# Eighteen loads open instead of fourteen in the late weight stream, and two ScalarE and VectorE orders changed

## The chip, the cores and the metric

The kernel runs on the eight NeuronCores of one Trainium2 chip, one program on all of them with other data on each. The metric is device time in microseconds (us) of the slowest core.

## What is computed

One decoder block over 1024 tokens of width 1024, in float32. Cut to what matters here:

```python
h = rmsnorm(x, norm1_g); proj = h @ w_in                 # aq ak av gq gk gv gr glr ga gb
attn_out = dilated_attention_mixer(aq, ak, av)           # 12 heads of 128, three dilations
o_gla = silu(gr) * rmsnorm(gla_chunked(gq, gk, gv, log_a), gla_norm_g)   # 4 heads
mix = sigmoid(ga) * (attn_out @ w_branch_a) + sigmoid(gb) * (o_gla @ w_branch_b)
x = x + mix @ w_out
g, u = split(rmsnorm(x, norm2_g) @ w_ffn_in)             # hidden width 2816
x = x + (silu(g) * u) @ w_ffn_down
return rmsnorm(x, norm_f_g)
```

## The kernel before

Each core makes the output of 128 tokens, every fourth one of its half of the sequence, and reads every weight that this needs. The weights come as one stream of 170 **units** of 128x1024 floats (512 KB), in the order of `PLAN`. Eight of them (`x`, in the middle) are blocks of the tokens instead. Each unit goes through four hands:

- SyncE's queue issues the load of unit n into `raw[RAW[n]]` (L433), once TensorE is through with unit `BEFORE_LOAD[n]` (the count `multiplied`). That is the unit which last used the buffer, or unit n - `LANDINGS`, whichever is later; there is a landing semaphore for each n modulo `LANDINGS`.
- ScalarE rounds it to the fp32r type into `wbuf[WHI[n]]` (L1043, `round_until`), once it has landed and TensorE is through with unit `BEFORE_ROUND[n]`, the last user of that tile.
- VectorE subtracts the rounded tile from the raw one and leaves the low part in the raw tile's place (L1371, `split_until`).
- TensorE multiplies both parts, in three products for one float32 product: low part, high part, high part times the low part of the other operand (L549 to L551 for most units, L1006 to L1008 for those of the last weight, L917 and L930 for `x` and `wv`).

So a unit holds one load buffer from its load to its last product, and one rounded tile from its rounding to the same point. `buffer_plan` hands the buffers out ahead of time. From unit 60 (`LATE`, the first `x`) twelve more 4 KB buffers are free (`LATE_BUFFERS`): five are used for loads, seven for rounded tiles. With the nine load buffers held by then that makes fourteen loads and twelve rounded tiles; from unit 79 (`LATEST`) two more tiles make fourteen of each. The late buffers may be filled once the decayed scores of all four heads of linear attention are ready (`at_ready`), as they lie over tiles used until then.

Every engine has one queue in an order that is written out by hand. Between two steps of other work, `round_until(n)` and `split_until(n)` do all units up to n, and `ahead(name, lead)` all up to `lead` units past the last one of `name`. What stands behind them in the queue has to wait for them.

Two places matter here. **The last head's scores**: during units `ga0` (52 to 55) and `ga1` (56 to 59), `round_scores(3)` on ScalarE (L1215, L1219) and `keep_causal(3)` and `split_scores(3)` on VectorE (L1656 to L1662, L1668, L1673) make the scores of head 3, after TensorE's last products for them (L837, behind the first unit of `ga0`). **The feed-forward part** begins at unit 104: steps f = 0 to 10 with four units `in{f}` and two units `down{f}` each. TensorE's order from f = 2 is in{f}, two transposes (L606), down{f-2}, then a last part with down9 and down10. ScalarE's SiLU of step f (L1331) and VectorE's product (L1804) stand between roundings and splits of later units:

```python
for f in range(FFN_STEPS + 1):
    if f < FFN_STEPS:
        ahead(f"in{f}", FFN_AHEAD if f < FFN_STEPS - 1 else 2)
        group_done(act, f"in{f}")
    ...
    if f == FFN_STEPS - 1:
        round_until(LAST[f"down{f - 1}"])
```

`FFN_AHEAD` is 4. After the last product come the residual sum (L1773), the last norm and the store.

Of the kernel before, what the change touches and what calls it, by code (L numbers as in the profile page):

```python
# [55 lines left out]
FFN_STEPS = FFN // 256  # L56
# [10 lines left out]
FFN_AHEAD = 4  # L67
# [37 lines left out]
UNITS = len(PLAN)  # L105
FIRST = {}
LAST = {}
# [9 lines left out]
             160, 164, 168, 172, 176, 180, 36, 40, 44, 48, 196, 200, 68, 76)  # L117
OWN_BUFFERS, BORROWED, HALF_BUFFERS, SCORE_BUFFERS = range(12), range(12, 20), range(20, 22), range(22, 26)
LATE_BUFFERS, LATEST_BUFFERS = range(26, 38), range(38, 40)
LANDINGS = 14  # L120
ROUNDED_FIRST, ROUNDED_MID = 8, 5
BORROWED_UNTIL = FIRST["v2"]
HALF_FROM = FIRST["q0"]
# [4 lines left out]
def buffer_plan():  # L128

    free = {b: -1 for b in (*OWN_BUFFERS, *BORROWED)}  # L130
    to_load = {*range(ROUNDED_FIRST, len(OWN_BUFFERS)), *BORROWED}
    to_round = {*range(ROUNDED_FIRST)}
    raw_of, whi_of, before_load, before_round = [], [], [], []
    for n in range(UNITS):
        if n == BORROWED_UNTIL:
            to_load -= {*BORROWED}
            to_load |= {*range(ROUNDED_MID, ROUNDED_FIRST)}
            to_round -= {*range(ROUNDED_MID, ROUNDED_FIRST)}
        if n == HALF_FROM:
            free.update({b: LAST["v2"] for b in HALF_BUFFERS})  # L140
            to_load |= {*HALF_BUFFERS}
        if n == SCORES_FROM:
            free.update({b: 0 for b in SCORE_BUFFERS})
            to_load |= {*SCORE_BUFFERS}
        if n == SCORES_UNTIL:
            to_load -= {*SCORE_BUFFERS}
        if n == LATE:
            free.update({b: LATE - 1 for b in LATE_BUFFERS})
            to_load |= {*LATE_BUFFERS[:5]}
            to_round |= {*LATE_BUFFERS[5:]}  # L150
        if n == LATEST:
            free.update({b: LATEST - 1 for b in LATEST_BUFFERS})
            to_round |= {*LATEST_BUFFERS}
        raw = min(to_load, key=lambda b: (free[b], b))
        whi = min(to_round, key=lambda b: (free[b], b))
        raw_of.append(raw)
        whi_of.append(whi)
        before_load.append(max(free[raw], n - LANDINGS))
        before_round.append(free[whi])
        free[raw] = free[whi] = n  # L160
    return raw_of, whi_of, before_load, before_round


RAW, WHI, BEFORE_LOAD, BEFORE_ROUND = buffer_plan()
LAST_BORROWER = max(n for n in range(UNITS) if {RAW[n], WHI[n]} & {*BORROWED})
LAST_IN_SCORES = max(n for n in range(UNITS) if RAW[n] in SCORE_BUFFERS)
FIRST_LATE_LOADS = {RAW.index(b) for b in LATE_BUFFERS[:5]}
FIRST_LATE_ROUNDS = {WHI.index(b) for b in LATE_BUFFERS[5:]}


XT_AFTER = [FIRST["k2"] + 2 * k for k in range(KC)]
# [14 lines left out]
def block_program(nc):  # L186
# [25 lines left out]
    with ExitStack() as ctx:  # L212
# [139 lines left out]

        loaded = [sem(f"loaded{s}") for s in range(LANDINGS)]
        rounded, split, multiplied = (sem(n) for n in ("rounded", "split", "multiplied"))
# [668 lines left out]
        def _(act):  # L1023
# [10 lines left out]
            def round_until(n):  # L1034

                while sent[0] <= min(n, UNITS - 1):
                    u = sent[0]
                    if BEFORE_ROUND[u] >= 0:
                        act.wait_ge(multiplied, BEFORE_ROUND[u] + 1)
                    if u in FIRST_LATE_ROUNDS:  # L1040
                        act.wait_ge(at_ready, 2 * HEADS)
                    act.wait_ge(loaded[u % LANDINGS], 16 * (u // LANDINGS + 1))
                    act.activation(rounded_or_low[WHI[u]][:, :], raw[RAW[u]][:, :], ACT.Copy).then_inc(rounded, 1)  # L1043
                    sent[0] += 1

            def ahead(name, lead=AHEAD):
                round_until(LAST[name] + lead)
# [212 lines left out]
            output_gate(0)  # L1260
            round_until(FIRST["ga0"] + 3)
            output_gate(1)
            round_until(FIRST["ga1"] + 2)
            round_scores(3)

            def branch_gate(name, n, b, dst, signal):
# [55 lines left out]
            root_of(rstd2, rstd2, root2)  # L1322
            for f in range(FFN_STEPS + 1):
                if f < FFN_STEPS:
                    ahead(f"in{f}", FFN_AHEAD if f < FFN_STEPS - 1 else 2)
                    group_done(act, f"in{f}")
                    if f >= 2:
                        act.wait_ge(hidden_ready, f - 1)
                    if f == 0:
                        act.wait_ge(rstd2_ready, 1)  # L1330
                    act.activation(silu_g[f % 2][:, :], ps[:, f % 2, 0:256], ACT.Silu, scale=rstd2).then_inc(silu_ready, 1)  # L1331
                if f >= 1:
                    g = f - 1
                    act.wait_ge(hid_turned, g + 1)
                    if g >= 2:
                        group_done(act, f"down{g - 2}")
                    act.activation(hid_hi[g % 2][:, :, :], ps[:, 2 + g % 2, 0:256].rearrange("p (c q) -> p c q", c=2),
                                   ACT.Copy).then_inc(hid_rounded, 1)
                if f == FFN_STEPS - 1:
                    round_until(LAST[f"down{f - 1}"])  # L1340
                elif f == FFN_STEPS:
                    round_until(UNITS - 1)
            root_table(3)
# [10 lines left out]
        def _(dve):  # L1354
# [11 lines left out]
            def split_until(n):  # L1366

                while sent[0] <= min(n, UNITS - 1):
                    u = sent[0]
                    dve.wait_ge(rounded, u + 1)  # L1370
                    dve.tensor_tensor(rounded_or_low[RAW[u]][:, :], raw[RAW[u]][:, :],  # L1371
                                      rounded_or_low[WHI[u]][:, :].bitcast(F32), ALU.subtract).then_inc(split, 1)
                    sent[0] += 1

            def ahead(name, lead=AHEAD):
                split_until(LAST[name] + lead)
# [337 lines left out]
            split_scores(2)  # L1714
            split_until(FIRST["ga0"] - 1)
            decay_keys(3)
            split_until(FIRST["ga1"] + 1)
            keep_causal(3)
            split_scores(3)

            for c in range(KC):
# [75 lines left out]
            dve.wait_ge(rstd2_ready, 1)  # L1797
            for f in range(FFN_STEPS + 1):
                if f < FFN_STEPS:
                    ahead(f"in{f}", FFN_AHEAD if f < FFN_STEPS - 1 else 2)  # L1800
                    dve.wait_ge(silu_ready, f + 1)
                    if f >= 2:
                        dve.wait_ge(hid_turned, f - 1)
                    dve.scalar_tensor_tensor(hidden[f % 2][:, :], ps[:, f % 2, 256:HALF], rstd2, silu_g[f % 2][:, :],  # L1804
                                             ALU.mult, ALU.mult).then_inc(hidden_ready, 1)
                if f >= 1:
                    g = f - 1
                    dve.wait_ge(hid_rounded, g + 1)
                    dve.tensor_tensor(hid_lo[g % 2][:, :, :], ps[:, 2 + g % 2, 0:256].rearrange("p (c q) -> p c q", c=2),
                                      hid_hi[g % 2][:, :, :].bitcast(F32), ALU.subtract).then_inc(hid_ready, 1)  # L1810
                if f == FFN_STEPS - 1:
                    split_until(LAST[f"down{f - 1}"])
                elif f == FFN_STEPS:
                    split_until(UNITS - 1)
            for n in range(2):
# [132 lines left out]
```

## Time and profile before

| | us |
|---|---|
| median of 3 runs | 453.48 |
| the three runs | 470.1, 453.48, 435.82 |
| the profiled execution | 438.49 |
| its slowest core (core 2), first to last instruction | 436.7 |
| its core 0 | 436.2 |
| its fastest core (core 1) | 433.9 |

The profiled execution lasted 1.8 us longer than the span of its slowest core. All times within the trace are counted from that core's first instruction. A time on core 0 is counted from core 0's own.

### The profile page before, as it was taken

Reading aid. Unit: us, or ns where it says so; the run is one execution under the profiler, and the core shown is the slowest. Engines: PE = TensorE matmul, PEld = TensorE weight load, DVE = VectorE, ACT = ScalarE, POOL = GpSimd, SP = SyncE. Lnnn points to the kernel's source line nnn. Section 1 sums busy time; section 2 is a strip of 40 time slices with the busy share of each in tenths; the row PEclk is TensorE's granted clock in tenths of the full one; section 3 lists DMA queues with packets and bytes.
Section 4 is the critical chain, followed back from the end, with each engine's and each line's share of the span. In section 5 each row is a group of like instructions: output and inputs, shape, how many; then the busy total and the mean of one; then the engine's idle time right before and its main releaser. Section 6 shows DMA issues by size and latency. Waiting matters only on the chain.

```text
span 436.7 us, 5893 instructions; the slowest of 8 cores (433.9 to 436.7 us)
## 1 busy us (share of the span) xinstructions
PE 415.9 (95%) x2210; PEld 345.9 (79%) x2210; DVE 338.8 (78%) x454; ACT 285.2 (65%) x400; POOL 17.6 (4%) x36
## 2 busy tenths in 40 slices
PE   2989999999999999999999999999999999999994
PEld 2968998896978778878887798898887788888763
DVE  2579889865559596788957678955999999888795
ACT  4665768648824186366758667547677978776774
POOL 1100000000200000100300002000000000000000
PEclk9999999999999999999999999999999999999999
DMA  7999999995622100104939999987999999999971
GB/s 201 253 337 326 341 292 277 302 328 154 230 86 66 50 6 2 30 2 133 296 68 331 335 318 330 314 248 195 293 324 325 348 317 326 322 341 330 305 283 48
DMA packets 29083, 102.75 MB, mean 235 GB/s; under 512 B 3584, under 2 KB 3712, under 8 KB 29056
## 3 DMA queue, kind: packets, MB, share of 16 engines
q1 hardware_dynamic: 27216, 96.62, 69.7%
q10 hardware_dynamic: 1152, 4.19, 3.0%
q0 software_dynamic: 688, 1.58, 1.3%
q8 instruction: 17, 0.28, 0.3%
q14 instruction: 10, 0.08, 0.1%
HBM read 101.85 MB, written 0.52 MB: 234 GB/s over the span
## 4 chain that ended last, share of the span: by engine, by line
PE 77%; DMA 7%; DVE 7%; ACT 5%; SPq 2%; issue 1%; ACTq 0%
PE ps L595 18%; PE ps L917 8%; PE ps L549 8%; PE ps L551 8%; PE ps L550 8%; DMA raw<-wstream 7%; DVE wbuf L1371 4%; PE ps L572 3%; PE ps L574 3%; PE ps L573 3%; PE ps L930 2%; PE ps L606 2%; PE ps L1006 2%; ACT wbuf L1043 2%; PE ps L1008 2%; PE ps L1007 2%
## 5 line engine op out<-in xcount | busy, mean ns | idle before, releaser
L1371 DVE TENSOR_TENSOR wbuf<-raw,wbuf 128x1024 fp32r<-128x1024 f32 x170 | 203.3, 1235 | 31.1 <-ACT wbuf L1043 30.5
L1043 ACT ACTIVATE wbuf<-raw 128x1024 fp32r<-128x1024 f32 x170 | 171.9, 1055 | 37.3 <-DMA raw<-wstream 29.5
L549 PE MATMUL ps<-wbuf,h_hi 128*128 128x512 f32 x168 | 67.6, 402 | 2.0 <-DVE wbuf L1371 1.6
L551 PE MATMUL ps<-wbuf,h_lo 128*128 128x512 f32 x168 | 65.6, 390 | 0.0
L550 PE MATMUL ps<-wbuf,h_hi 128*128 128x512 f32 x168 | 65.6, 390 | 0.0
L595 PE MATMUL ps<-ht_hi,wbuf 128*128 128x512 f32 (+3 forms) x256 | 60.0, 356 | 0.0
L595 PEld LDWEIGHTS ps<-ht_hi,wbuf 128*128 128x128 f32 x256 | 44.3, 188 | 6.7
L549 PEld LDWEIGHTS ps<-wbuf,h_hi 128*128 128x128 f32 x168 | 31.6, 188 | 12.2 <-DVE wbuf L1371 4.4
L595 PE MATMUL ps<-ht_lo,wbuf 128*128 128x512 f32 (+3 forms) x128 | 37.1, 371 | 0.0
L551 PEld LDWEIGHTS ps<-wbuf,h_lo 128*128 128x128 f32 x168 | 31.5, 188 | 6.9
L550 PEld LDWEIGHTS ps<-wbuf,h_hi 128*128 128x128 f32 x168 | 31.6, 188 | 5.7
L917 PE MATMUL ps<-at_hi,wbuf 128*128 128x512 f32 (+3 forms) x128 | 34.0, 356 | 0.0
L917 PEld LDWEIGHTS ps<-at_hi,wbuf 128*128 128x128 f32 x128 | 22.8, 188 | 3.4
L595 PEld LDWEIGHTS ps<-ht_lo,wbuf 128*128 128x128 f32 x128 | 21.7, 189 | 4.0 <-issue 1.5
L917 PE MATMUL ps<-at_lo,wbuf 128*128 128x512 f32 (+1 forms) x64 | 22.4, 350 | 0.0
L1278 ACT ACTIVATE ah_hi<-ps,vecs 128x512 fp32r<-128x512 f32 x8 | 5.5, 688 | 23.0 <-PE ps L917 23.0
L1006 PE MATMUL ps<-wbuf,hid_hi 128*128 128x512 f32 x44 | 18.1, 411 | 0.0
L641 PE MATMUL ps<-h_hi,wbuf 128*128 128x256 f32 x64 | 9.4, 302 | 8.6 <-ACT wbuf L1043 8.6
L1008 PE MATMUL ps<-wbuf,hid_lo 128*128 128x512 f32 x44 | 17.3, 393 | 0.0
L1007 PE MATMUL ps<-wbuf,hid_hi 128*128 128x512 f32 x44 | 17.2, 391 | 0.0
L1724 DVE SCALAR_TENSOR_TENSOR ah_lo<-ps,vecs,ah_hi 128x512 fp32r<-128x512 f32 x8 | 6.0, 750 | 14.1 <-ACT ah_hi L1278 14.1
L1104 ACT ACTIVATE p<-p,stats 128x256 f32<-128x256 f32 x12 | 6.0, 498 | 16.0 <-DVE stats L1441 16.0
(246 smaller groups left out, 687.2 us busy)
## 6 DMA issues: line engine op xcount, KB each, us to landing
raw<-wstream SPq DMA_DIRECT2D x162, 512.0 KB, 10.7
xt_raw<-xt SPq DMA_DIRECT2D x8, 512.0 KB, 16.3
x_all<-xtok ACTq DMA_DIRECT2D x8, 512.0 KB, 6.5
raw<-xblk SPq DMA_DIRECT2D x8, 512.0 KB, 8.7
x_raw<-x3t SPq DMA_DIRECT2D x4, 256.0 KB, 7.8
x<-xtok SPq DMA_DIRECT2D x1, 512.0 KB, 7.6
gain_sb<-gain SPq DMA_DIRECT2D x1, 512.0 KB, 8.2
gainf_sb<-gainf SPq DMA_DIRECT2D x1, 512.0 KB, 9.7
```

The lines of the kernel that those rows point to most:

```text
L549: pe.matmul(dst, x_hi[:, k, :], w_lo[:, kk, :], start=first, stop=False)
L550: pe.matmul(dst, x_hi[:, k, :], w_hi[:, kk, :], start=False, stop=False)
L551: mm = pe.matmul(dst, x_lo[:, k, :], w_hi[:, kk, :], start=False, stop=last)
L572: pe.matmul(bank(b), x_hi(k, t), w_lo[:, kk, :], start=(k == 0), stop=False)
L573: pe.matmul(bank(b), x_hi(k, t), w_hi[:, kk, :], start=False, stop=False)
L595: mm = pe.matmul(flat[:, at:at + m], a[:, kk, cols], x(k, at - h * width, m), start=at // HALF not in opened, stop=(k == KC - 1 and a is w ...
L917: mm = pe.matmul(dst[:, :, q:P], a[:, t, :], s[:, :, t, q:P], start=(t == 0 and s is at_lo), stop=(t == KC - 1 and a is x_lo), skip_group_ ...
L1006: pe.matmul(bank(4 + half), x_hi, w_lo[:, kk, :], start=first, stop=False)
L1007: pe.matmul(bank(4 + half), x_hi, w_hi[:, kk, :], start=False, stop=False)
L1008: mm = pe.matmul(bank(4 + half), x_lo, w_hi[:, kk, :], start=False, stop=last)
L1043: act.activation(rounded_or_low[WHI[u]][:, :], raw[RAW[u]][:, :], ACT.Copy).then_inc(rounded, 1)
L1371: dve.tensor_tensor(rounded_or_low[RAW[u]][:, :], raw[RAW[u]][:, :], rounded_or_low[WHI[u]][:, :].bitcast(F32), ALU.subtract).then_inc(spl ...
```

## The change

The late stream gets four more loads and four fewer rounded tiles: of the twelve buffers that come free at unit 60, nine now take loads and three rounded tiles. Load n waits for unit n - 18 at the latest. From unit 60 there are eight rounded tiles, and from unit 79 ten. ScalarE and VectorE do the last head's scores earlier in their queues. In the last feed-forward step they go four units past `in10` instead of two before its SiLU, and one unit further after it.

```diff
-LANDINGS = 14
+LANDINGS = 18
+LATE_LOADS = 9
...
-            to_load |= {*LATE_BUFFERS[:5]}
-            to_round |= {*LATE_BUFFERS[5:]}
+            to_load |= {*LATE_BUFFERS[:LATE_LOADS]}
+            to_round |= {*LATE_BUFFERS[LATE_LOADS:]}
...
-FIRST_LATE_LOADS = {RAW.index(b) for b in LATE_BUFFERS[:5]}
-FIRST_LATE_ROUNDS = {WHI.index(b) for b in LATE_BUFFERS[5:]}
+FIRST_LATE_LOADS = {RAW.index(b) for b in LATE_BUFFERS[:LATE_LOADS]}
+FIRST_LATE_ROUNDS = {WHI.index(b) for b in LATE_BUFFERS[LATE_LOADS:]}
...
-            round_until(FIRST["ga1"] + 2)
+            round_until(FIRST["ga1"])
             round_scores(3)
...
-                    ahead(f"in{f}", FFN_AHEAD if f < FFN_STEPS - 1 else 2)
+                    ahead(f"in{f}", FFN_AHEAD)
...
-                    round_until(LAST[f"down{f - 1}"])
+                    round_until(UNITS - 2)
...
-            split_until(FIRST["ga1"] + 1)
+            split_until(LAST["ga0"])
             keep_causal(3)
+            split_until(FIRST["ga1"])
             split_scores(3)
```

VectorE's two lines in the feed-forward part change in the same way as ScalarE's. Line numbers of the changed kernel are one higher than before, and two higher at VectorE's end.

SyncE's queue, the loads of units 73 to 78. The number behind `raw` is the buffer's; the last number is the program's own. Before:

```order
L433 DMA raw30_83<-wstream 128x1024
L433 DMA raw6_59<-wstream 128x1024
L433 DMA raw7_60<-xblk 128x1024
L433 DMA raw8_61<-wstream 128x1024
L433 DMA raw9_62<-wstream 128x1024
L433 DMA raw10_63<-wstream 128x1024
```

After:

```order
L434 DMA raw30_83<-wstream 128x1024
L434 DMA raw31_84<-wstream 128x1024
L434 DMA raw32_85<-xblk 128x1024
L434 DMA raw33_86<-wstream 128x1024
L434 DMA raw34_87<-wstream 128x1024
L434 DMA raw6_59<-wstream 128x1024
```

Units 74 to 77 now go to four buffers of their own (31 to 34), so that buffer 6, which unit 60 used, is needed again at unit 78 instead of unit 74. The same distance, 18 instead of 14, holds for every later unit.

ScalarE's queue at the last head's scores, from unit 55 (the last of `ga0`) on. Before:

```order
L1043 ACTIVATE wbuf2_95<-raw11_64 128x1024
L1043 ACTIVATE wbuf3_96<-raw20_73 128x1024
L1043 ACTIVATE wbuf4_97<-raw21_74 128x1024
L1215 ACTIVATE at_hi_139<-ps,stats_167 128x128 x4
L1219 ACTIVATE at_hi_139<-at_own_187,stats_167 128x128 x4
L1269 ACT_TABLE_LOAD
L1269 ACTIVATE sig_a_199<-ps,stats_167 128x512
L1043 ACTIVATE wbuf0_93<-raw5_58 128x1024
```

After:

```order
L1044 ACTIVATE wbuf2_95<-raw11_64 128x1024
L1216 ACTIVATE at_hi_139<-ps,stats_167 128x128 x4
L1220 ACTIVATE at_hi_139<-at_own_187,stats_167 128x128 x4
L1044 ACTIVATE wbuf3_96<-raw20_73 128x1024
L1044 ACTIVATE wbuf4_97<-raw21_74 128x1024
L1270 ACT_TABLE_LOAD
L1270 ACTIVATE sig_a_199<-ps,stats_167 128x512
L1044 ACTIVATE wbuf0_93<-raw5_58 128x1024
```

The first row is the rounding of unit 56, the first of `ga1`. The scores moved ahead of units 57 and 58; the gate's table load, the gate and unit 59 stay behind all of them. VectorE's queue changes alike: `keep_causal(3)` stands ahead of the split of unit 56, `split_scores(3)` right behind it, and the split of unit 57 follows.

ScalarE's queue in the last feed-forward step, from the rounding of unit 162 on. Before:

```order
L1043 ACTIVATE wbuf34_127<-raw20_73 128x1024
L1043 ACTIVATE wbuf35_128<-raw21_74 128x1024
L1331 ACTIVATE silu_g0_219<-ps,stats_167 128x256
L1337 ACTIVATE hid_hi1_224<-ps 128x256
L1043 ACTIVATE wbuf36_129<-raw5_58 128x1024
L1043 ACTIVATE wbuf37_130<-raw26_79 128x1024
L1337 ACTIVATE hid_hi0_223<-ps 128x256
L1043 ACTIVATE wbuf1_94<-raw27_80 128x1024
L1043 ACTIVATE wbuf2_95<-raw28_81 128x1024
```

After:

```order
L1044 ACTIVATE wbuf1_94<-raw31_84 128x1024
L1044 ACTIVATE wbuf2_95<-raw32_85 128x1024
L1044 ACTIVATE wbuf3_96<-raw33_86 128x1024
L1044 ACTIVATE wbuf38_131<-raw34_87 128x1024
L1332 ACTIVATE silu_g0_219<-ps,stats_167 128x256
L1338 ACTIVATE hid_hi1_224<-ps 128x256
L1044 ACTIVATE wbuf39_132<-raw6_59 128x1024
L1338 ACTIVATE hid_hi0_223<-ps 128x256
L1044 ACTIVATE wbuf4_97<-raw7_60 128x1024
```

The rows before begin with units 164 and 165, those after too. The SiLU of step 10 now stands behind units 166 and 167 (both halves of down9), and unit 168 ahead of the last `hid_hi`.

## Rows read from the trace of the kernel before

**Rows 1.** The page: the span and the engines' busy times.

```profile
span 436.7 us, 5893 instructions; the slowest of 8 cores (433.9 to 436.7 us)
...
PE 415.9 (95%) x2210; PEld 345.9 (79%) x2210; DVE 338.8 (78%) x454; ACT 285.2 (65%) x400; POOL 17.6 (4%) x36
```

**Rows 2.** All cores: span and mean granted TensorE clock.

```profile
core 0: 436.2 us, clock 0.997
...
core 2: 436.7 us, clock 0.999
```

**Rows 3.** Core 0 by windows: length, engines' busy us, PEclk, DMA share, GB/s.

```profile
280.00:290.00 10.00, 10.00 (x55) 8.73 (x54) 8.30 (x9) 7.13 (x8) 0.00 (x0) 1.00 0.87 288
290.00:300.00 10.00, 10.00 (x58) 8.89 (x57) 4.86 (x5) 3.16 (x4) 0.00 (x0) 1.00 0.75 245
300.00:310.00 10.00, 9.82 (x61) 8.62 (x60) 6.18 (x11) 7.92 (x19) 0.00 (x0) 1.00 0.74 213
310.00:350.00 40.00, 39.37 (x179) 31.23 (x179) 38.90 (x44) 31.58 (x41) 0.00 (x0) 1.00 0.99 330
350.00:400.00 50.00, 50.00 (x227) 41.19 (x226) 45.66 (x49) 37.76 (x46) 0.00 (x0) 1.00 1.00 329
400.00:425.00 25.00, 24.73 (x107) 18.52 (x107) 21.06 (x22) 18.60 (x23) 0.00 (x0) 1.00 0.93 305
```

**Rows 4.** Load buffers on core 0, window 280 to 300, then 400 to 408.

```profile
DMA to landing us min/median/max: 4.2/5.8/7.2
...
DMA to landing us min/median/max: 16.6/17.1/17.2
```

**Rows 5.** Core 0, the chain that ended last: start us, us, what.

```profile
385.42 0.23 PE ps L551
...
393.83 0.23 PE ps L551
...
397.06 15.99 DMA raw<-wstream
...
420.22 0.23 PE ps L551
...
428.32 0.24 PE ps L1008
```

**Rows 6.** Core 2, the same chain.

```profile
393.34 0.23 PE ps L551
...
420.92 0.23 PE ps L551
...
428.75 0.25 PE ps L1008
```

**Rows 7.** Core 0, last head's scores, ScalarE in order of time.

```profile
234.53 1.06 ACT L1043 ACTIVATE wbuf<-raw 128x1024 fp32r<-128x1024 f32 x1 [0.50 <-PE ps L551]
235.49 1.12 ACT L1215 ACTIVATE at_hi<-ps,stats 128x128 fp32r<-128x128 f32 x4
...
237.79 1.28 ACT L1269 ACT_TABLE_LOAD   x1
...
239.67 3.89 ACT L1043 ACTIVATE wbuf<-raw 128x1024 fp32r<-128x1024 f32 x4
```

**Rows 8.** The same place, VectorE.

```profile
235.20 0.74 DVE L1656 COPY_PREDICATED at_own<-gla_mask,ps 128x512 f32<-128x512 int32 x1
...
238.87 1.22 DVE L1371 TENSOR_TENSOR wbuf<-raw,wbuf 128x1024 fp32r<-128x1024 f32 x1
240.75 4.63 DVE L1371 TENSOR_TENSOR wbuf<-raw,wbuf 128x1024 fp32r<-128x1024 f32 x4 [0.67 <-ACT wbuf L1043]
```

**Rows 9.** The same place, TensorE.

```profile
232.27 0.75 PE L837 MATMUL ps<-q_pair,k_end 128*128 128x96 f32 x6
...
240.14 0.50 PE L549 MATMUL ps<-wbuf,h_hi 128*128 128x512 f32 x1 [0.19 <-DVE wbuf L1371]
...
242.03 0.50 PE L549 MATMUL ps<-wbuf,h_hi 128*128 128x512 f32 x1 [0.24 <-DVE wbuf L1371]
```

More of the change, by code:

```diff
@@ L1799, in _ @@
                 if f < FFN_STEPS:
-                    ahead(f"in{f}", FFN_AHEAD if f < FFN_STEPS - 1 else 2)
+                    ahead(f"in{f}", FFN_AHEAD)
                     dve.wait_ge(silu_ready, f + 1)
@@ L1811, in _ @@
                 if f == FFN_STEPS - 1:
-                    split_until(LAST[f"down{f - 1}"])
+                    split_until(UNITS - 2)
                 elif f == FFN_STEPS:
```

## The prediction, made before the changed kernel ran

> **What bounds the kernel now.** The page comes first: TensorE is busy in 415.9 of 436.7 us [rows 1], at a granted clock of at least 0.997 on the two cores that matter here, so at its upper level of 2.4 GHz [rows 2]. A change that adds and removes no work can win only what TensorE waits, or lose by making it wait. So I looked at both places of the change for the waits of TensorE, on core 0 (436.2 us) and on core 2 (436.7 us, the slowest), because the slowest core sets the time.
>
> The chain of core 0 shows TensorE's own pace in the feed-forward part. The last L551 of in6 starts at 385.42 and that of in7 at 393.83, 8.41 us later, for six units and two transposes [rows 5]. So a unit takes 1.36 us and the transposes some 0.25: 6 x 1.36 + 0.25 = 8.41. From in7 to in10 are three such steps, 25.23 us, but L551 of in10 starts at 420.22, after 26.39: **1.16 us lost**. From there to the last L1008 of the first half of down10 TensorE has two transposes, down8, again two, down9 and one unit, 2 x 2.97 + 1.36 = 7.30. The chain has 428.32 - 420.22 = 8.10: **0.80 lost**. Together 1.96 us on core 0. The same subtraction on core 2 gives 27.58 - 25.23 = 2.35 and 7.83 - 7.30 = 0.53, 2.88 us [rows 6]. After that the profile's own chain goes through the residual sum and the norm, which the change doesn't touch.
>
> What TensorE waits for there is the load stream: the chain has a piece of 15.99 us of one load, from 397.06 [rows 5]. Over the whole part the load of unit n is issued when unit n - 14 has been multiplied. That gives it 14 x 8.41/6 = 19.6 us until TensorE wants unit n done. Rounding takes 1.06 [rows 7], the split 1.22 [rows 8], and the product 1.36 plus about 0.9 of start and hand-over, my estimate: some 4.6 in all. So 15.0 us are left for issue to landing. In 280 to 300 the median of that is 5.8, in 400 to 408 it is 17.1 [rows 4]. The overrun, 17.1 - 15.0 = 2.1 us, is the 1.96 that TensorE loses. The queue grows since a step of six units wants 6 x 0.524 MB in 8.41 us, 374 GB/s, while the stream brings 329 with its DMA share at 1.00 [rows 3]: 1.60 us a unit against 1.40. The part lives on a store of loaded units, and the store runs dry at about 400.
>
> **The change: four more loads.** The store is filled where TensorE is slower than the stream. In 280 to 310 core 0 has DMA shares of 0.87, 0.75 and 0.74 [rows 3], 6.4 us of DMA time not used because the load waited for unit n - 14. By bytes, 288, 245 and 213 GB/s against 329 leave 7.5 us. With n - 18, four more units may come, 4 x 1.60 = 6.4 us. So the landings of the whole feed-forward part come about 6.4 us earlier. The allowance rises to 18 x 1.40 - 4.6 = 20.6; the issue moves 4 x 1.40 = 5.6 earlier, so that issue to landing at the end is 17.1 + 5.6 - 6.4 = 16.3. It is under the allowance by 4 us: TensorE waits no more. **-1.96 on core 0, -2.88 on core 2.** It takes only 2 to 3 of the 6.4 us. This saves nothing ahead of 350: in 310 to 350 it is VectorE that is full, 38.90 of 40 us [rows 3], with the loads in time. The issues themselves only move within SyncE's queue, ahead of nothing but other loads; the three constants loaded behind unit 68 keep their place, as units up to 73 wait for what they waited for.
>
> **The change: four fewer rounded tiles.** Between units 60 and 79 the rounding of n now waits for unit n - 8, later for n - 10. In the feed-forward part ScalarE at SiLU f - 1 has behind it the last unit of in{f-1}, and then rounds at most ten units past it, which is what ten tiles hold; nothing waits. At `x` 4 to 7 some roundings do wait now, for instance the last `wv` for `x` 5. Behind them stand `ah_hi` and what follows, but there the engines have most room: ScalarE is busy in 3.16 and VectorE in 4.86 of the 10 us from 290 [rows 3]. A rounding put between costs 1.06, and TensorE asks for its `ah` a whole `x` block later. I take 0. Bounds: no gain, as a tile less helps nobody; a loss of at most 1.06 once on TensorE's path.
>
> **The change: the last head's scores.** The last products for them start at 232.27 and last 0.75, so they could be rounded from 233.1 [rows 9]. They are at 235.49 [rows 7], since ScalarE takes two units first. TensorE doesn't wait for the scores. It waits for the splits of units 58 and 59, before 240.14 and before 242.03 [rows 9], 0.4 and 0.5 us against its pace. In the new order both engines start the scores at 233.1. ScalarE needs 2.30 for them (235.49 to 237.79) and 2.0 for units 57 and 58: it comes to the table load at about 237.5 in place of 237.79, and to unit 59 at 239.4 in place of 239.67 [rows 7]. VectorE masks, splits unit 56 and the scores (1.1, 1.2, 2.3), and is at unit 57 by 237.7, at 58 by 238.9, at 59 by 240.5 in place of 240.75 [rows 8]. The split of 57 is now ready only at 238.9, where TensorE wants it at 238.4: a new wait of about 0.8 with hand-over. What follows is then ready, and unit 59 starts at 241.8 to 241.9 in place of 242.03. Gain **0.2** on core 0. On core 2, where unit 58 is now waited for longer, I estimate 0.6. Bounds: -0.9, both waits gone, and +0.8, the new wait without the gain.
>
> **The change: the last step.** With `in10` + 4, units 166 and 167 are rounded and split ahead of SiLU 10 instead of behind it. If they are there, it costs nothing, since ScalarE has 2 x 1.06 us to do either way and 12.4 us to spare in 350 to 400 [rows 3]. It keeps unit 168 from waiting behind `hid_hi` of step 10, which may win a tenth or two; I count 0. If they are not there, it costs; that is the second rival.
>
> **Sum.** Core 0: 436.2 - 1.96 - 0.2 = 434.0. Core 2: 436.7 - 2.9 - 0.6 = 433.2. The slowest falls from 436.7 to 434.0, and with the 1.8 us around the span the profiled execution of 438.49 becomes **435.8 us**, 0.6% less. A measurement of this kernel can tell about 2% from no change, so this is within it. The three runs shown lie at 470.1, 453.48 and 435.82; the profiled one is near the lowest of them, and nothing in its trace accounts for the other two. A median of a few runs of the changed kernel may therefore stand near 436 or, like the one shown, near 453.5 - 2.7 = 450.8.
>
> **Rivals.** (1) **Nothing changes**: the stream is the limit everywhere and the holes of 280 to 310 can't be filled, or the new order gives back the little. For it: in 310 to 400 the share is 0.99 to 1.00 [rows 3]. Against it: the holes are holes of the issue, with issue to landing at its shortest there, 5.8 us [rows 4]. Time 438.5.
>
> (2) **SiLU 10 held up, slower than before.** ScalarE's queue now has the rounding of unit 167 ahead of SiLU 10, and VectorE's its split ahead of `hidden`. At present these stand behind the SiLU. In a stream that brings a unit in 1.60 us, with TensorE some 4.6 us behind each landing, unit 167 lands 4 x 1.60 - 4.6 = 1.8 us after in10, whose last unit is 163, is done. If the landings don't move, SiLU 10 waits for that, for the rounding of 1.06, and `hidden` for the split of 1.22 and itself (some 0.5): 4.6 us. Of these 2.7 are hidden by down8, which leaves 1.8 or so on the path of down9. That gives 438.5 - 0.2 + 1.8 = 440.1. The point is how much earlier the landings come. As in10 is then done up to 2.9 us earlier too, it begins to cost below 1.8 + 2.9 = 4.7 us; I expect 6.4. What speaks for it is that the cores take from one another: while core 0's holes are filled, so are the others', and each then brings less than 329 GB/s.
>
> The Trainium skill (HBM Reference, Specifications (TRN2)) has this as a rule: two cores share one memory domain, about 358 GB/s each when both stream, near 425 alone. By that rule a core's hole is partly its neighbour's gain, and filling it would move the landings by less than 6.4 us, towards this rival's 440.1. The trace agrees only in part: the steady 329 is under 358 on core 0, but it is held just as well where the share is 1.00 for 90 us, and the holes lie at the same place on all cores.
>
> (3) **More goes**: both waits at the last head vanish (-0.9 in place of -0.2), since unit 57 turns out not to wait. Core 0 then ends at 436.2 - 1.96 - 0.9 = 433.3, and the time is 435.1. For over 2%, 8.8 us, no row has waits enough.
>
> **How the numbers follow.** Forecast 0.60, (1) 0.15, (2) 0.12, (3) 0.08, something that the trace doesn't show 0.05. All four cases lie within 2% of before; a measurement may still come out beyond it, more easily faster. So faster by over 2% 0.09, within 2% 0.84, slower 0.07. The bounds on top of (2), losses of 1.06 and 0.8 in place of the gain of 0.2, give 440.1 + 0.2 + 1.9 = 442.2; below, (3) and the scatter of some 3 us between the cores' spans (433.9 to 436.7 [rows 1]) give 431.5. For the median of runs that scatter as those shown, the upper end is carried to 455.
>
> **What would show it.** In the trace of after: DMA shares near 1.00 from 280 to 310; issue to landing at 400 to 408 near 16 us, with no wait of ScalarE for loads behind 400; 8.41 us for each step from in7 to in10 and 7.30 behind it; the first split wait at unit 57, and unit 60 begun 0.2 to 0.6 us earlier. Wrong would be: landings moved by less than 4.7 us, SiLU 10 that waits for a load, or `ah_hi` late for the tiles.

## The result, and the profile after

The changed kernel takes **435.1 us** (median of 11 runs), the kernel before 436.42 (11 runs, same comparison). The ratio is 0.9967, with an interval of 0.9954 to 0.9981: 0.33% faster, small but outside its uncertainty. In some runs of either kernel one die or both ran slower and the time was 453 to 492 us; the ratios and all medians from here on leave those out. For this pair these medians are 434.7 and 436.15 us, 1.4 us apart. A ratio is taken over all runs that are kept and differs from the quotient of two medians by up to 0.2%.

The profiled execution of the changed kernel took 435.1 us and is one of its eleven runs. That of before took 438.49 and is none of them: it lies above the whole range of 435.45 to 437.48 us in which the kept runs of before stand. On which chip it ran is not on record.

The page and the list of cores of the changed kernel, to be laid beside [rows 1, 2]:

```profile
span 433.2 us, 5897 instructions; the slowest of 8 cores (430.4 to 433.2 us)
...
PE 413.9 (96%) x2210; PEld 347.9 (80%) x2210; DVE 337.2 (78%) x454; ACT 283.3 (65%) x400; POOL 17.6 (4%) x36
```

```profile
core 0: 432.3 us, clock 0.995
...
core 2: 432.5 us, clock 0.997
core 3: 433.2 us, clock 0.995
```

The same windows of core 0 as in [rows 3] (length, busy us of TensorE, weight loads, VectorE, ScalarE, GpSimd, then clock, DMA share, GB/s):

```profile
280.00:290.00 10.00, 10.00 (x55) 8.71 (x54) 6.91 (x8) 5.66 (x6) 0.00 (x0) 1.00 1.00 336
290.00:300.00 10.00, 9.82 (x63) 8.90 (x62) 4.82 (x5) 4.99 (x6) 0.00 (x0) 1.00 0.96 317
300.00:310.00 10.00, 10.00 (x55) 8.57 (x55) 7.61 (x12) 8.25 (x21) 0.00 (x0) 1.00 0.90 283
310.00:350.00 40.00, 39.36 (x180) 31.29 (x179) 38.89 (x44) 30.32 (x40) 0.00 (x0) 1.00 1.00 332
350.00:400.00 50.00, 50.00 (x226) 41.18 (x226) 46.84 (x50) 38.40 (x48) 0.00 (x0) 1.00 1.01 333
400.00:425.00 25.00, 25.00 (x116) 20.55 (x115) 20.22 (x23) 17.37 (x23) 0.00 (x0) 1.00 0.53 180
```

The DMA shares of 280 to 310 are 1.00, 0.96, 0.90 where they were 0.87, 0.75, 0.74. In these 30 us the core takes 9.4 MB in place of 7.5, and the stream is done early: in 400 to 425 the share is 0.53. TensorE has no gap left there: 25.00 of 25 us against 24.73. The load buffers of core 0, as in [rows 4], for loads issued in 280 to 300 and then in 400 to 408 (now a single load, the last of the stream):

```profile
DMA to landing us min/median/max: 4.7/9.7/11.7
...
DMA to landing us min/median/max: 15.5/15.5/15.5
```

The chain that ended last on core 0 (start, us, what) answers to [rows 5]; the lines are one further down in the code, so L552 is the former L551 and L1009 the former L1008:

```profile
391.64 0.23 PE ps L552
...
400.06 0.23 PE ps L552
...
408.47 0.23 PE ps L552
...
416.88 0.23 PE ps L552
...
424.19 0.24 PE ps L1009
```

These are the last products of in7 to in10 and of the first half of down10. Three steps of 8.42, 8.41 and 8.41 us, 25.24 in all for 26.39 before, and 7.31 behind them for 8.10. There is no piece of a load in it any more. The waits of core 0 from 400 to 433 (waiter, line, what for: total us, count, mean) name no DMA; the largest two are

```profile
ACT silu_g L1332 <- PE ps L552: 6.0, 3, 2.0
ACT square L1314 <- DVE x L1775: 2.6, 2, 2.0
```

**The last head.** ScalarE of core 0 in order of time, answering to [rows 7]:

```profile
231.31 1.14 ACT L1216 ACTIVATE at_hi<-ps,stats 128x128 fp32r<-128x128 f32 x4
232.42 1.28 ACT L1220 ACTIVATE at_hi<-at_own,stats 128x128 fp32r<-128x128 f32 x4
233.61 1.99 ACT L1044 ACTIVATE wbuf<-raw 128x1024 fp32r<-128x1024 f32 x2
235.62 1.28 ACT L1270 ACT_TABLE_LOAD   x1
```

VectorE, answering to [rows 8]:

```profile
231.31 0.76 DVE L1657 COPY_PREDICATED at_own<-gla_mask,ps 128x512 f32<-128x512 int32 x1 [1.45 <-PE ps L838]
232.31 1.21 DVE L1372 TENSOR_TENSOR wbuf<-raw,wbuf 128x1024 fp32r<-128x1024 f32 x1
...
235.53 2.35 DVE L1372 TENSOR_TENSOR wbuf<-raw,wbuf 128x1024 fp32r<-128x1024 f32 x2
238.58 4.63 DVE L1372 TENSOR_TENSOR wbuf<-raw,wbuf 128x1024 fp32r<-128x1024 f32 x4 [0.70 <-ACT wbuf L1044]
```

TensorE, answering to [rows 9]:

```profile
230.53 0.75 PE L838 MATMUL ps<-q_pair,k_end 128*128 128x96 f32 x6
...
236.80 0.50 PE L550 MATMUL ps<-wbuf,h_hi 128*128 128x512 f32 x1
...
239.86 0.50 PE L550 MATMUL ps<-wbuf,h_hi 128*128 128x512 f32 x1
...
241.35 0.39 PE L918 MATMUL ps<-at_lo,wbuf 128*128 128x512 f32 x1
```

ScalarE takes up the scores 0.03 us after the products end; before, 2.5 us after. From the last L838 to unit 60 it is now 10.82 us. In the kernel before the same product of unit 60 starts at 243.53, 11.26 after its 232.27: 0.44 won. Core 3, the slowest in this trace, won nothing there: unit 58 landed 4.0 us after unit 57, where core 0 has 1.2 us, and TensorE waits for the split of unit 59.

```profile
240.69 0.50 PE L550 MATMUL ps<-wbuf,h_hi 128*128 128x512 f32 x1 [0.80 <-DVE wbuf L1372]
```

So core 0's 3.9 us (436.2 to 432.3) divide: the last L838 is 1.74 us earlier. The buffer plan also lets loads 47 to 50 go four units sooner, but their issue has moved by 1.7 us like all the work ahead of them, so the 1.74 us come from before the first changed instruction. They are scatter between executions: the eight cores reach the end of unit 55 between 2.2 us earlier and 0.6 us later than in the trace of before. The head gives 0.44, in7 to in10 1.15, down10 0.79, and 0.2 comes back in the tail.

### The profile page after: what moved, and what is told of

It reads as the page before. It is cut to its first block, busy times and chain, and to the rows that moved or that the text cites. A ratio compares the mean times of both kernels' runs of the same rounds, so it can differ in the third digit from the quotient of the medians.

```text
span 433.2 us, 5897 instructions; the slowest of 8 cores (430.4 to 433.2 us)
## 1 busy us (share of the span) xinstructions
PE 413.9 (96%) x2210; PEld 347.9 (80%) x2210; DVE 337.2 (78%) x454; ACT 283.3 (65%) x400; POOL 17.6 (4%) x36
## 4 chain that ended last, share of the span: by engine, by line
PE 85%; DVE 5%; DMA 4%; ACT 4%; issue 1%; ACTq 0%; SPq 0%
PE ps L596 18%; PE ps L550 9%; PE ps L552 9%; PE ps L551 9%; PE ps L918 8%; PE ps L573 4%; PE ps L575 4%; PE ps L574 4%; PE ps L642 3%; DVE wbuf L1372 3%; PE ps L931 2%; PE ps L1009 2%; PE ps L1008 2%; PE ps L1007 2%; DMA raw<-xblk 2%; PE ps L607 2%
## 5 line engine op out<-in xcount | busy, mean ns | idle before, releaser
L1044 ACT ACTIVATE wbuf<-raw 128x1024 fp32r<-128x1024 f32 x170 | 169.5, 1054 | 26.3 <-DMA raw<-wstream 16.3
L552 PE MATMUL ps<-wbuf,h_lo 128*128 128x512 f32 x168 | 65.6, 390 | 0.0
L551 PE MATMUL ps<-wbuf,h_hi 128*128 128x512 f32 x168 | 65.5, 390 | 0.0
L552 PEld LDWEIGHTS ps<-wbuf,h_lo 128*128 128x128 f32 x168 | 31.5, 188 | 6.8
L551 PEld LDWEIGHTS ps<-wbuf,h_hi 128*128 128x128 f32 x168 | 31.6, 188 | 6.0
L642 PE MATMUL ps<-h_hi,wbuf 128*128 128x256 f32 x64 | 10.6, 327 | 9.6 <-ACT wbuf L1044 9.6
L642 PEld LDWEIGHTS ps<-h_hi,wbuf 128*128 128x128 f32 x64 | 10.0, 237 | 9.6 <-ACT wbuf L1044 9.6
L1009 PE MATMUL ps<-wbuf,hid_lo 128*128 128x512 f32 x44 | 17.2, 392 | 0.0
L1008 PE MATMUL ps<-wbuf,hid_hi 128*128 128x512 f32 x44 | 17.2, 391 | 0.0
L1332 ACT ACTIVATE silu_g<-ps,stats 128x256 f32<-128x256 f32 x11 | 5.2, 474 | 17.1 <-PE ps L552 17.1
## 6 DMA issues: line engine op xcount, KB each, us to landing
raw<-xblk SPq DMA_DIRECT2D x8, 512.0 KB, 12.4
```

The lines of the kernel that those rows point to most:

```text
L551: pe.matmul(dst, x_hi[:, k, :], w_hi[:, kk, :], start=False, stop=False)
L552: mm = pe.matmul(dst, x_lo[:, k, :], w_hi[:, kk, :], start=False, stop=last)
L642: mm = pe.matmul(flat[:, at:at + SUB], a[:, kk, h * HD:(h + 1) * HD], x[:, :, k, :], start=(k == 0 and x is h3_hi and a is w_hi and at % H ...
L1008: pe.matmul(bank(4 + half), x_hi, w_hi[:, kk, :], start=False, stop=False)
L1009: mm = pe.matmul(bank(4 + half), x_lo, w_hi[:, kk, :], start=False, stop=last)
```

## The experiments

The first four ran on chip A beside the kernel before (median 438.78), the next four on chip B (436.42), the last three on chip C (438.88). "Lost time" below is worked out from TensorE's count of finished units: what in7 to in10 takes beyond 25.23 us, and in10 to unit 168 beyond 7.30, as the mean of the eight cores of one trace. For before it is 2.46 (1.16 to 3.37) and 0.53 us; for the changed kernel 0.02 and 0.01. The kernel before was traced once only, so this one trace is what every experiment is laid beside.

**Deeper stream alone.**

```diff
-LANDINGS = 14
+LANDINGS = 18
+LATE_LOADS = 9
-            to_load |= {*LATE_BUFFERS[:5]}
-            to_round |= {*LATE_BUFFERS[5:]}
+            to_load |= {*LATE_BUFFERS[:LATE_LOADS]}
+            to_round |= {*LATE_BUFFERS[LATE_LOADS:]}
```

> The kernel before with the deeper stream alone: LANDINGS 18, nine late buffers for loads, three for rounded tiles; both orders as before. Theory A (the unused DMA time of 280 to 310 is filled, so the landings come about 6 us earlier and TensorE's waits from in7 to the end go): units 147 to 169 in 30.9 us on every core instead of 32.9 to 34.8, most of the change's gain, a ratio to the kernel before of about 0.995 to 0.997. Theory B (the gain comes from the two orders): ratio 1.000, and the feed-forward waits stay.

Measured: 436.61 us, ratio 0.9933 (0.9911 to 0.9956), rather more than expected. Lost time 0.02 and 0.29. Its holes are as full as those of the complete change; core 0:

```profile
280.00:290.00 10.00, 10.00 (x55) 8.73 (x54) 6.91 (x8) 5.92 (x7) 0.00 (x0) 1.00 1.01 326
...
300.00:310.00 10.00, 9.82 (x56) 8.37 (x55) 7.23 (x13) 8.26 (x20) 0.00 (x0) 1.00 1.01 298
```

The stream alone does all of what was to be won in in7 to in10. What stays, 0.29 us behind in10, is the order: ScalarE of core 0 rounds units 166 and 167 behind SiLU 10:

```profile
418.05 0.47 ACT L1332 ACTIVATE silu_g<-ps,stats 128x256 f32<-128x256 f32 x1 [3.76 <-PE ps L552]
418.69 2.01 ACT L1044 ACTIVATE wbuf<-raw 128x1024 fp32r<-128x1024 f32 x2
```

The changed kernel has rounded both ahead of SiLU 10, and only unit 168 stands behind it:

```profile
417.15 0.47 ACT L1332 ACTIVATE silu_g<-ps,stats 128x256 f32<-128x256 f32 x1 [1.98 <-PE ps L552]
417.79 1.06 ACT L1044 ACTIVATE wbuf<-raw 128x1024 fp32r<-128x1024 f32 x1
```

The four fewer rounded tiles are in both: units 60 to 83 take 55.35 us in these two as in before, to 0.01. They cost nothing.

**Last head's order alone.**

```diff
-            round_until(FIRST["ga1"] + 2)
+            round_until(FIRST["ga1"])
...
-            split_until(FIRST["ga1"] + 1)
+            split_until(LAST["ga0"])
             keep_causal(3)
+            split_until(FIRST["ga1"])
             split_scores(3)
```

> The kernel before with only the last head's scores moved ahead of the roundings and splits of units 57 and 58. Theory A: TensorE takes about 4.7 us instead of 5.1 from the end of unit 56 to the end of unit 59 on most cores, 0.4 us less, and nothing later changes; ratio 0.999. Theory B (the order carries the gain): 1 us or more.

Measured: 438.8 us, ratio 1.0 (0.9983 to 1.0016). The time from unit 56 to unit 59 falls from 5.15 to 4.68 us as a mean of the cores, so the order does what it says. But lost time in in7 to in10 grows from 2.46 to 2.76 and behind in10 from 0.53 to 0.67, and core 0 loses 2.7 us more ahead of unit 147. This fits a tail that is set by when units land, where a TensorE that arrives earlier waits longer; but cores of one trace differ by more than 0.44 us, and the interval of the ratio would hold a gain of 0.47 us as well as none. So it isn't shown that the edit alone is worth nothing.

Behind the deeper stream it counts in full, by the traces. From unit 55 to unit 169 TensorE takes 191.04 us with the stream alone and 190.30 with the complete change (mean of the cores, traces of chips B and C). Of these 0.74 us, 0.29 are the last step's and 0.45 the last head's.

**Last step's order alone.**

```diff
-                    ahead(f"in{f}", FFN_AHEAD if f < FFN_STEPS - 1 else 2)
+                    ahead(f"in{f}", FFN_AHEAD)
...
-                    round_until(LAST[f"down{f - 1}"])
+                    round_until(UNITS - 2)
```

(and the same two on VectorE, with `split_until`)

> The kernel before with only the last step's order changed (in10 + 4 ahead of its SiLU), with fourteen loads. My second rival priced this: the landings don't move, SiLU 10 waits behind the rounding of unit 167, and down9 comes 1.6 to 1.8 us late. Theory A and that rival alike say 1.5 to 2 us slower than before, ratio 1.004. Theory B (ScalarE and VectorE reach the units sooner) says 0.2 us faster.

Measured: 441.78 us, ratio 1.0059 (1.0036 to 1.0083), slower by 2.6 us. Lost time behind in10 is 3.14 (1.37 to 4.55), 2.6 more than before. Core 4 shows the mechanism. Its chain ahead of down9:

```profile
403.81 18.64 DMA raw<-wstream
422.53 1.07 ACT wbuf L1043
423.66 1.11 issue
424.77 0.49 DVE hidden L1804
425.30 0.44 PE ps L606 x2
```

Its ScalarE in order of time:

```profile
422.53 1.06 ACT L1043 ACTIVATE wbuf<-raw 128x1024 fp32r<-128x1024 f32 x1 [0.20 <-DMA raw<-wstream]
423.50 0.45 ACT L1331 ACTIVATE silu_g<-ps,stats 128x256 f32<-128x256 f32 x1
```

By the count of units in10 is done at 420.37, but SiLU 10 starts at 423.50: unit 167's load, landed at 422.45, stands ahead of it in the queue. VectorE's `hidden` then waits for the split, and the transposes of L606 wait for `hidden`, 2.3 us in one wait:

```profile
PEld ps L606 <- DVE hidden L1804: 2.3, 1, 2.3
```

But 2.3 us aren't the 3.96 that core 4 loses. The rest is TensorE's clock. After this wait core 4 is granted its lower level of 1.2 GHz for a stretch of down9 and down10; core 5, after a wait of 2.4 us, keeps the upper one (PEclk is the first of the last three numbers):

```profile
427.00:430.00 3.00, 3.00 (x9) 2.33 (x8) 1.27 (x2) 1.59 (x3) 0.00 (x0) 0.50 0.00 0
```

```profile
424.00:428.00 4.00, 4.00 (x19) 3.31 (x19) 2.62 (x3) 2.82 (x4) 0.00 (x0) 1.00 0.00 0
```

The eight cores fall into two groups. Where the clock stays (1, 2, 5, 7), the lost time is how late unit 167 lands after in10 plus 0.3 us (1.10 late and 1.37 lost on core 1, 2.56 and 2.82 on core 7). Where it falls (0, 3, 4, 6), it is the lateness plus 1.9 us (1.94 and 3.82 on core 3). The lower clock costs 1.6 us on four of eight cores. The waits were 2.2 to 2.4 us on the four where it falls and 1.4 to 2.7 on the others, so their length alone doesn't decide it; what does, the runs don't show.

**The deeper stream, but only from in2 on**, so after the holes.

```diff
-        before_load.append(max(free[raw], n - LANDINGS))
+        before_load.append(max(free[raw], n - (14 if n < FIRST["in2"] else LANDINGS)))
```

(on top of the first experiment's edit)

> The deeper stream with its buffers, but a load may run eighteen units ahead only from in2 (unit 112) on; before that it still waits for unit n - 14. Theory A (it is the unused DMA time ahead of 310 that pays): the DMA is full when the rule changes, the issues come 5.6 us earlier and the landings don't; issue to landing grows to about 23 us and TensorE's waits stay as before, ratio 1.000. Rival (the longer allowance itself takes the waits away, wherever it begins): units 147 to 169 in 30.9 us, ratio as for the deeper stream everywhere.

Measured: 439.89 us, ratio 1.002 (1.0004 to 1.0037), if anything slower. Lost time 3.67 and 0.63. Core 2 has its holes back (share 0.82) and then a full link (stretch, then the same columns as above):

```profile
280.00:310.00 30.00, 29.82 (x170) 26.17 (x169) 19.34 (x25) 18.67 (x32) 0.00 (x0) 1.00 0.82 247
350.00:400.00 50.00, 49.52 (x223) 40.15 (x222) 44.13 (x47) 36.61 (x44) 0.00 (x0) 1.00 0.99 328
```

Its loads issued in 350 to 370, and its waits from 390 to 432:

```profile
DMA to landing us min/median/max: 18.4/19.3/20.4
```

```profile
ACT wbuf L1044 <- DMA raw<-wstream: 10.2, 16, 1.1
```

Four more loads open make the queue longer, and each then takes longer, though not the 23 us that I had expected. **This tells the causes apart:** 18 loads win because they use link time of 280 to 310 that was idle, not because more are open when the stream is short. Why it loses 1.2 us more than before in in7 to in10 isn't settled.

**The changed kernel once more, and with 16 loads.** On chip B:

> The changed kernel once more, beside the kernel before. What is open is the size: my sum gave 2.7 us less, the runs of the first comparison 1.3 to 1.5. Theory A (the size hangs on how fast the stream is on that chip in those runs; each core gains 0.4 at the last head and what it lost from unit 147 on): on a chip where the kernel before stands near 439 the ratio is 0.991 to 0.994, with 30.9 us from unit 147 to 169. Rival (the profiled execution overstates the waits everywhere): ratio 0.997 again.

Measured: 434.58 us, ratio 0.9943 (0.9912 to 0.9973); lost time 0.01 and 0.00. The kernel before stood at 436.42 here and not near 439, so of theory A this run shows only the 30.93 us from unit 147 to unit 169; chip C tests its ratio, below. The interval holds both 0.997 and 0.994.

```diff
-LANDINGS = 18
-LATE_LOADS = 9
+LANDINGS = 16
+LATE_LOADS = 7
```

> The changed kernel with LANDINGS 16, seven late buffers for loads, five for rounded tiles. Theory A counts the store by units: landings 2 x 1.6 = 3.2 us earlier than before instead of 6.4. That covers waits of 2 to 3.2 us but is under the 4.7 us from which SiLU 10 waits for unit 167, so 31.2 to 32.5 us from unit 147 to 169 and a ratio to the changed kernel of 1.001 to 1.003. Rival (any deeper stream does, depth is not counted): 30.9 us as with eighteen.

Measured: 434.85 us, ratio 0.9947 (0.9903 to 0.9991), from four runs; the time can't be told from the changed kernel's beside it. The trace can: units 147 to 169 take 31.53 us as a mean of the cores (30.93 to 32.82), in the middle of the 31.2 to 32.5 expected. Lost time is 0.01 and 0.60, the latter from 0.00 to 1.89. Here the point of decision of rival 2 is seen within one kernel. On core 0 unit 167 landed at 418.83, 1.60 us after in10 was done (417.23), and 1.89 us are lost. On core 3 it landed 0.8 us before, and none are. ScalarE of core 0 has the unit's rounding right ahead of SiLU 10 again:

```profile
418.91 1.06 ACT L1044 ACTIVATE wbuf<-raw 128x1024 fp32r<-128x1024 f32 x1 [0.18 <-PE ps L1009]
419.88 0.45 ACT L1332 ACTIVATE silu_g<-ps,stats 128x256 f32<-128x256 f32 x1
```

The wait is shown with a matmul as its end, since that semaphore was set last by the profile's reckoning. As a mean of the cores unit 167 lands 2.0 us after in10 with 14 loads and just as in10 is done with 16. With 18 it lands before in10 is done, but by how much differs by trace: 3.8 us in the trace of the result, 4.5 on chip B, 1.7 on chip C (0.4 on its core 2), 1.4 with the stream alone on chip A.

**More lead on the way to the feed-forward part.** The idea was that VectorE, full from 310 to 350, should enter that part with fewer splits outstanding.

```diff
-LATE_AHEAD = (2, 4, 5, 6, 7, 8, 8, 8)
+LATE_AHEAD = (2, 4, 5, 6, 7, 8, 8, 9)
```

> The changed kernel with unit 90 rounded and split ahead of the last ah_hi and ah_lo instead of behind them (last entry of LATE_AHEAD 9 instead of 8). This moves 1.06 us of ScalarE and 1.22 us of VectorE into 295 to 300, where both have room, out of 310 to 350, where VectorE is full. If VectorE's backlog is what sets units 95 to 113 now (18.6 + 9.2 us, against 16.3 and 8.2 of plain products and some 1.5 us of transposes), up to 1.2 us go, ratio to the changed kernel 0.997 to 1.000. If it is the chain of sum, norm and transposes there, nothing changes.

Measured: 435.16 us, ratio 0.9958 (0.9928 to 0.9988), no better than the changed kernel beside it.

With 16 loads, and so two more rounded tiles, the last entry may be 11:

> The same idea with twelve and fourteen rounded tiles: sixteen loads, and units 90 to 92 ahead of the last ah_hi. If VectorE's backlog sets units 95 to 113, up to 2 us go there, against 0.3 to 1.5 us that the shallower stream gives back behind unit 147: ratio to the changed kernel 0.996 to 1.001. If it doesn't, 1.001 to 1.003 like sixteen loads alone.

Measured: 436.51 and 438.72 us, two runs and so no ratio. The trace shows a new loss: units 60 to 83 take 56.48 us for 55.35 elsewhere. ScalarE of core 0 rounds five units ahead of the last `ah_hi`:

```profile
293.13 4.85 ACT L1044 ACTIVATE wbuf<-raw 128x1024 fp32r<-128x1024 f32 x5
298.06 0.69 ACT L1279 ACTIVATE ah_hi<-ps,vecs 128x512 fp32r<-128x512 f32 x1
```

and TensorE waits 1.30 us for what follows, where the changed kernel has a wait of 0.18:

```profile
300.80 0.47 PE L931 MATMUL ps<-wbuf,ah_hi 128*128 128x256 f32 x2 [1.30 <-DVE ah_lo L1726]
```

Then the same lead by another place, behind the last `ah_hi` and not ahead of it, together with last entry 9:

```diff
-            round_until(WV_UNIT[KC - 1] + 8)
+            round_until(WV_UNIT[KC - 1] + 9)
...
-            split_until(WV_UNIT[KC - 1] + 8)
+            split_until(WV_UNIT[KC - 1] + 9)
```

> The changed kernel with unit 90 ahead of the last ah_hi and ah_lo as tried, and now unit 92 as well ahead of the norm of linear attention (round_until and split_until to WV_UNIT[7] + 9 instead of + 8), so that VectorE really has one split less between there and the second norm. TensorE's waits for VectorE in units 95 to 113 are some 1.5 us together. If they come from VectorE's backlog, 0.5 to 1.2 us of them go (27.8 us from unit 95 to 113 becomes 26.7 to 27.3), ratio to the changed kernel 0.997 to 0.999. If they come from the chain of sum, norm and transposes alone, 27.8 us stay.

> The same, and the small load of the linear attention's gain moves behind unit 59 in SyncE's queue, where it stood behind unit 55 and held back the loads of units 56 to 59 for 17 us until gk3 was done. These four then land before TensorE or ScalarE wants them. On cores where unit 58's or 57's landing was late (5.4 us from unit 56 to 59 on core 3 of the changed kernel) 4.7 us are left; on the others nothing changes. The slowest core gains 0 to 0.7 us more than without it.

(that one also moves the load of the gain for the heads behind the last load of `ga1`: `if n == LAST["ga1"]:` for `LAST["ga0"]`)

> The changed kernel beside these two on their chip, as their yardstick. By theory A it stands at 434.7, whatever the kernel before has on this chip, since nothing in it waits for the stream any more.

Measured on chip C: 435.23 us, ratio 0.9919 (0.9893 to 0.9944), without the gain's move; 434.94, 0.9906 (0.9884 to 0.9928), with it; and the changed kernel itself 435.2, 0.9912 (0.989 to 0.9934). The three can't be told apart. With the kernel before at 438.88 the changed kernel's 0.9912 is what theory A of the run on chip B had forecast (0.991 to 0.994). No core had a late unit 58 in any of these three traces, so the gain's move, which does issue unit 56 0.7 us after unit 55 in place of 18, had nothing to win. The edit of the lead does what it says too. VectorE of core 1, in the kernel without the gain's move, has three splits ahead of `mix` (3.49 us) where the changed kernel on chip B had four (4.62 us from 308.60, and `mix` at 313.14 with no wait):

```profile
309.19 3.49 DVE L1372 TENSOR_TENSOR wbuf<-raw,wbuf 128x1024 fp32r<-128x1024 f32 x3
...
313.57 0.69 DVE L1759 TENSOR_TENSOR mix<-ps,sig_b 128x512 f32<-128x512 f32 x1 [0.90 <-PE ps L552]
```

Now `mix` waits 0.90 us for the matmul where it had stood in VectorE's queue, and it comes only 0.16 us sooner, counted from the start of `gla_lo` (306.85 here, 306.26 there). Units 95 to 113 take 27.85 us in all of these variants. One split less ahead of that stretch wins nothing, so my theory of the backlog fell. That the chain through residual sum, norm and transposes sets it is what is left; no run tests it by itself.

## Why the prediction came out as it did

- **The pace and what is lost.** 8.41 us per step and 7.30 behind in10 were read from a chain; both are what is left when no load is late, on all eight cores (lost time 0.02 and 0.01). Core 0's 1.16 + 0.80 became 1.15 + 0.79 won. This step was right.
- **Why it is won.** The holes of 280 to 310 filled to 1.00, 0.96 and 0.90 on core 0, and the loads issued last on core 0 took 15.2 to 15.8 us where 16.3 was forecast. The fourth experiment shows that the holes are the cause: with them left open nothing is won. The first rival, that they can't be filled, fell.
- **How far the landings moved.** 6.4 us were forecast, and so unit 167 at 6.4 - 4.7 = 1.7 us before in10 is done. Against TensorE's own pace it came 2.0 + 3.8 + 2.4 = 8.2 us earlier in the trace of the result, but 6.2 on chip C and 5.9 with the stream alone on chip A. The size was right for a stream as fast as that in the trace of before, 328 GB/s over 310 to 400 as a mean of its cores; chips A and C have 328 and 329. The trace of the result has 332, 1.5% more, which over the 100 us from 310 on is 1.5 us, and the filled holes are 1.9 MB, 5.7 us at 328 GB/s. Together 7.2 of the 8.2 us; 1 us stays unexplained.
- **The rate beside a neighbour.** The second rival's reason was that all cores fill their holes at once. They do: over 280 to 310 the eight cores of the changed kernel take 292 to 327 GB/s at shares of 0.93 to 1.00, for 244 to 273 before. The Trainium skill (HBM Reference, Specifications (TRN2)) gives about 358 GB/s to each core when both of a domain stream. The measurement agrees that this is near what a core gets, and decides for some 330; there was room for the neighbour too.
- **Rounded tiles.** 0 forecast, 0 measured (55.35 us before and after).
- **Last head.** The sum was near, a step in it was not. I forecast 0.2 on core 0 and 0.6 on core 2, and a new wait of 0.8 us at unit 57, with nothing late behind it. Core 0 won 0.44 and core 2 0.8, where unit 58 had landed late in the trace of before. By the count of finished units, core 0 before takes 0.5 us over TensorE's pace of 1.36 at unit 58 and as much at unit 59. Now it takes 0.25 over at unit 57 and 0.3 at unit 59. So the new wait was a third of what I priced, and a part of the old one stayed. Unit 57's split ended at 5.4 us after the products, not 5.9: my estimate of the hand-overs was too long. On core 3, 5.43 us remained from unit 56 to 59 where seven cores had 4.68. There the loads of units 58 and 59 were late, which no order of ScalarE and VectorE mends.
- **Last step.** I counted 0 and gave all of the 7.30 to the stream. The stream alone leaves 7.59; 0.29 us is the order's, more than the "tenth or two".
- **Rival 2** was a true mechanism with a price too low: 1.8 us forecast, 2.6 measured with the stream unmoved. Its sum of waits holds on the four cores that kept their clock, where the loss is the lateness of unit 167 plus 0.3 us; from the mean lateness of 2.06 us that is 2.3, 1.8 more than before. What it left out is the lower clock after the wait, 1.6 us on four of eight cores, 0.8 as a mean. The changed kernel escapes this by a margin of 0.4 to 5 us, depending on core and chip. With 18 loads too it can run out: on chip C, in the variant with units 90 and 92 moved ahead, unit 167 landed 0.23 us after in10 on core 3, and 0.54 us were lost.
- **The sum.** 435.8 us forecast and 435.1 measured. But the term that failed is the difference: I forecast -2.7 us (0.6%) from one profiled execution, and the medians gave -1.4 (0.33%). The reason is in where I started from: 438.49 lies above all eight kept runs of before in that comparison. It is close to what chips A and C gave for before, 438.78 and 438.88, and on chip C the same pair differs by 3.7 us, on chip B (436.42) by 1.8. The changed kernel is at 434.7, 434.58 and 435.2 in the three comparisons. So what the change wins is what the kernel before happens to lose to its loads. The stream's rate goes with it: over 310 to 400, 326 to 329 GB/s as a mean of the cores in every trace of chips A and C and in the one of before, 331 to 333 in those of chip B and of the result. That the slower stream is what makes the kernel before lose more is likely but not shown, as it was never traced where the stream is faster.
- **Luck in it.** The forecast had core 0 last, at 434.0. It came at 432.3, and 1.74 us of that is scatter ahead of the change; without it core 0 would stand at 434.0. The slowest was core 3, at 433.2, with its late unit 58, which the forecast didn't have.
- **Slips in the working.** By bytes the holes are 7.3 us, not 7.5. ScalarE has 12.2 us to spare in 350 to 400, not 12.4. The terms named for the lower end of the range, 435.1 less 2.8, give 432.3, not 431.5. Nothing else rests on these. The median near 450.8 didn't come; the range's upper end was far too high for it.

## What to carry to other kernels

More loads open win only link time that is idle ahead of the shortage: look for shares under 1.00 before it, and don't expect anything where they are 1.00 already. A step put behind later loads in an in-order queue is a bet on when they land. Work out the margin on more than one trace: here 2.0 us late cost 2.6 us, in part through TensorE's clock after the wait, and 1.4 to 4.5 us early won 0.3. An edit upstream of a wait on a stream may win nothing that can be measured until that wait is gone; its 0.45 us were there in the traces once it was. A gain that consists of waits for a stream has to be measured on several chips.

## What of the hardware was not expected

- TensorE's pace without late loads was the same on every core and in all three comparisons: 30.93 us from unit 147 to unit 169 on 22 of the 24 cores traced with the changed kernel and 31.01 on the other two, while the kernel before had 32.9 to 34.8.
- After a wait of 2.2 to 2.4 us for `hidden`, TensorE's granted clock fell to 0.50 on four of eight cores of one execution; on the other four it stayed at 1.00 after waits of 1.4 to 2.7 us. Where it fell, that cost 1.6 us.
- All eight cores streaming at once, core 0 kept up 332 and 333 GB/s in 310 to 400 with 18 loads open, 330 and 329 with 14 [rows 3], at a share of 1.00 both times. The difference is not the depth: with 18 loads open chips A and C gave 328 and 329 GB/s.
- Issue to landing grew with the queue, from a median of 5.8 us on a link with idle time to 19.3 with 18 loads open on a full one, for the same 0.5 MB.
